# First convolution tap of the up-projection on ScalarE, with VectorE working on three successive tiles in one round

## The diff under test

ScalarE makes the first tap with its scale and bias for gate and value. VectorE's round j now adds the halves of tile j, makes the later two taps of tile j-1 and the product of tile j-2; the last round makes up what is left. The banks are given back by the product instead of the sum of the halves. GpSimd's low part comes one round later, and the copy of the halves waits for its buffer by a semaphore of its own.

```diff
@@ -214,10 +214,12 @@
         self.half, self.halves = self.sb("second_half", [P, 2, 2, EXT]), []
         self.half_ready = self.sem("second_half_ready")
 
-    def copy_half(self, act, R, n, width, scale=1.0, tiles=2):
+    def copy_half(self, act, R, n, width, scale=1.0, tiles=2, reuse=None):
 
         i = len(self.halves)
-        if i >= 2:
+        if reuse:
+            act.wait_ge(*reuse)
+        elif i >= 2:
             before, name = self.halves[i - 2]
             before.wait_freed(act, name)
         self.halves.append((R, n))
@@ -2026,8 +2028,8 @@
     rs = g.sb("x3_rstd", [P, LOC], ctx=ctx)
     gcol = g.sb("norm_final_col", [P, KT], ctx=ctx)
     landed = {n: g.sem(f"{n}_landed") for n in ("conv_state", "conv_weight", "conv_bias", "norm_final")}
-    gap_r, news_r, conv_r, silu_r, ff_r, ahi_r, alo_r, x3_r, sq_r, xg_r, rs_r, y_r = (g.sem(n) for n in (
-        "gap_filled", "new_conv_ready", "conv_steps", "silu_done", "ffn_product_ready", "ffn_hi_ready",
+    taken_r, first_tap_r, gap_r, news_r, conv_r, silu_r, ahi_r, alo_r, x3_r, sq_r, xg_r, rs_r, y_r = (g.sem(n) for n in (
+        "conv_in_ready", "first_tap_done", "gap_filled", "new_conv_ready", "conv_steps", "silu_done", "ffn_hi_ready",
         "ffn_lo_ready", "x3_ready", "x3_squares_ready", "x3_gained", "x3_rstd_ready", "y_ready"))
     out_r = g.results_out
     names = [f"U{j}" for j in range(FT)] + [f"D{j}{h}" for j, h in DOWN_ORDER] + ["YN"]
@@ -2054,26 +2056,42 @@
 
         @block.scalar
         def _(act):
+            def first_tap(j):
+                act.wait_ge(gap_r, j + 1)
+                for h in range(2):
+                    ins = act.activation(conv_sums(R, j)[:, h, :], ext[:, j % 2, h, 0:LOC], ACT.Identity,
+                                         bias=cb[:, j, h:h + 1], scale=cw[:, j, h, 0:1])
+                ins.then_inc(first_tap_r, 1)
+
             def silu(j):
-                act.wait_ge(conv_r, 6 * j + 5)
+                act.wait_ge(conv_r, 4 * j + 3)
                 if j >= 2:
-                    act.wait_ge(ff_r, j - 1)
+                    R.wait_freed(act, f"U{j - 2}")
                 act.activation(sl[:, j % 2, :], conv_sums(R, j)[:, 0, :], ACT.Silu).then_inc(silu_r, 1)
 
             def high(j):
-                act.wait_ge(ff_r, j + 1)
+                R.wait_freed(act, f"U{j}")
                 act.activation(parts[:, j, 0, :], ff[:, j % 2, :], ACT.Copy).then_inc(ahi_r, 1)
             g.round_w(act, SLAB_AT["WO", 3] + AHEAD)
+            for n in ("conv_weight", "conv_bias"):
+                act.wait_ge(landed[n], 16)
+            last = FT - 1
             for j in range(FT):
-                g.copy_half(act, R, f"U{j}", EXT)
+                g.copy_half(act, R, f"U{j}", EXT, reuse=(taken_r, j - 1) if j >= 2 else None)
                 if j:
-                    silu(j - 1)
+                    first_tap(j - 1)
                 if j >= 2:
-                    high(j - 2)
+                    silu(j - 2)
+                if j >= 3:
+                    high(j - 3)
+                if j == last:
+                    first_tap(last)
+                    silu(last - 1)
+                    high(last - 2)
                 g.round_w(act, SLAB_AT["UP", j] + AHEAD)
-            high(FT - 2)
-            silu(FT - 1)
-            high(FT - 1)
+            silu(last)
+            high(last - 1)
+            high(last)
             for i, (j, h) in enumerate(DOWN_ORDER):
                 g.copy_half(act, R, f"D{j}{h}", LOC, tiles=1)
                 if i < len(DOWN_ORDER) - 1:
@@ -2094,36 +2112,37 @@
             def taken(j):
 
                 if j >= 2:
-                    dve.wait_ge(conv_r, 6 * (j - 1))
+                    dve.wait_ge(first_tap_r, j - 1)
+                    dve.wait_ge(conv_r, 4 * (j - 1))
                     dve.wait_ge(news_r, j - 1)
-                g.add_halves(dve, R, f"U{j}", ext[:, j % 2], EXT)
-
-            def conv(j):
-                e = ext[:, j % 2]
-                dve.wait_ge(gap_r, j + 1)
-                for tap in range(3):
+                a, b = g.halves_of(dve, R, f"U{j}", EXT)
+                dve.tensor_tensor(ext[:, j % 2], a, b, ALU.add).then_inc(taken_r, 1)
+
+            def later_taps(j):
+                dve.wait_ge(first_tap_r, j + 1)
+                for tap in (1, 2):
                     for h in range(2):
                         c = conv_sums(R, j)[:, h, :]
-                        src, w = e[:, h, tap:tap + LOC], cw[:, j, h, tap:tap + 1]
-                        if tap:
-                            dve.wait_ge(conv_r, 6 * j + (2 * tap - 1 if h == 0 else 2 * tap))
-                            ins = dve.scalar_tensor_tensor(c, src, w, c, ALU.mult, ALU.add)
-                        else:
-                            ins = dve.tensor_scalar(c, src, w, cb[:, j, h:h + 1], ALU.mult, ALU.add)
-                        ins.then_inc(conv_r, 1)
+                        if tap == 2:
+                            dve.wait_ge(conv_r, 4 * j + 1 + h)
+                        dve.scalar_tensor_tensor(c, ext[:, j % 2, h, tap:tap + LOC], cw[:, j, h, tap:tap + 1], c,
+                                                 ALU.mult, ALU.add).then_inc(conv_r, 1)
 
             def product(j):
                 dve.wait_ge(silu_r, j + 1)
-                dve.wait_ge(conv_r, 6 * j + 6)
+                dve.wait_ge(conv_r, 4 * j + 4)
                 if j >= 2:
                     dve.wait_ge(alo_r, j - 1)
-                dve.tensor_tensor(ff[:, j % 2, :], sl[:, j % 2, :], conv_sums(R, j)[:, 1, :], ALU.mult)\
-                    .then_inc(ff_r, 1)
+                R.freed(dve.tensor_tensor(ff[:, j % 2, :], sl[:, j % 2, :], conv_sums(R, j)[:, 1, :], ALU.mult), f"U{j}")
             g.rest_w_dve(dve, SLAB_AT["WO", 3] + AHEAD)
             for j in range(FT):
                 taken(j)
-                conv(j)
                 if j:
+                    later_taps(j - 1)
+                if j >= 2:
+                    product(j - 2)
+                if j == FT - 1:
+                    later_taps(j)
                     product(j - 1)
                 g.rest_w_dve(dve, SLAB_AT["UP", j] + AHEAD)
             product(FT - 1)
@@ -2160,12 +2179,14 @@
             pool.wait_ge(landed["conv_state"], 16)
             for j in range(FT):
                 e = ext[:, j % 2]
-                R.wait_freed(pool, f"U{j}")
+                pool.wait_ge(taken_r, j + 1)
                 pool.tensor_copy(e[:, :, GAP], cst[:, j]).then_inc(gap_r, 1)
                 pool.tensor_copy(news[:, j, :, 0:2], e[:, :, OWN:OWN + HALO])
                 pool.tensor_copy(news[:, j, :, 2:4], e[:, :, EXT - 2:EXT]).then_inc(news_r, 1)
-                if j >= 2:
-                    low(j - 2)
+                if j >= 3:
+                    low(j - 3)
+                if j == FT - 1:
+                    low(FT - 3)
                 g.rest_w(pool, SLAB_AT["UP", j] + AHEAD)
             low(FT - 2)
             low(FT - 1)
```

## The computation

```python
def _conv_ffn(h, conv_prev, w_up, conv_w, conv_b, w_down):
    u = h @ w_up
    L = u.shape[1]
    ext = jnp.concatenate([conv_prev.astype(u.dtype), u], axis=1)
    c = conv_b + sum(conv_w[j] * ext[:, j:j + L] for j in range(FFN_CONV))
    gate, val = jnp.split(c, 2, axis=-1)
    return (jax.nn.silu(gate) * val) @ w_down, ext[:, -(FFN_CONV - 1):]
```

## The kernel as it stood

| what | value |
|---|---|
| median of 3 runs | 1112.75 us (1107.79 to 1115.48) |
| profiled execution: time, span of the slowest core | 1115.28 us, 1113.1 us (core 1) |
| busy over the span: TensorE, VectorE, ScalarE, GpSimd | 88%, 52%, 40%, 42% |
| up-projection, 980 to 1000 us: TensorE, VectorE, ScalarE, GpSimd busy | 17.81, 18.85, 10.90, 13.92 us of 20 |
| granted TensorE clock there; DMA | 1.00; 222 GB/s |
| one tile on ScalarE there: rounding, copy of halves, high part, silu | 1901, 402, 328, 293 ns |
| on VectorE: sum of halves, each first tap, each later tap, product, remainder | 452, 428, 367, 298, 2040 to 2160 ns |
| on GpSimd: three copies, low part, remainder | 3 x 187, 472, 2393 ns |

### Its profile

One profiled execution on the slowest core, in us unless ns is written; L12 is line 12 of the kernel. 1 busy time (PEld: TensorE's weight loads), 2 busy tenths in 40 slices (PEclk: granted clock), 3 DMA queues, 4 the chain that ended last, 5 costly groups with the idle time before them and its releaser, 6 DMA issues. The chain is left out here.

```text
span 1113.1 us, 17829 instructions; the slowest of 8 cores (1098.2 to 1113.1 us)
## 1 busy us (share of the span) xinstructions
PE 984.5 (88%) x7522; PEld 934.4 (84%) x7522; DVE 579.1 (52%) x692; ACT 442.0 (40%) x577; POOL 466.9 (42%) x313
## 2 busy tenths in 40 slices
PE   5079998999989999899986968999999886988896
PEld 2079998999989999899976868998999886988796
DVE  5700523116132351314434898650469697799986
ACT  6411122402224114222425843431666455555544
POOL 0428313242225121421203667631377664566663
PEclk9999998999999999999997979896999898999989
DMA  8534122210222102131108715341577574566563
GB/s 262 104 108 138 50 82 81 81 49 18 83 81 92 54 8 113 39 91 49 39 11 272 266 60 190 116 151 74 190 247 256 200 264 152 195 225 225 175 201 109
DMA packets 31556, 144.73 MB, mean 130 GB/s; under 512 B 6080, under 2 KB 12224, under 8 KB 17654
## 3 DMA queue, kind: packets, MB, share of 16 engines
q1 hardware_dynamic: 25782, 130.53, 35.1%
q0 software_dynamic: 4032, 11.96, 3.7%
q10 hardware_dynamic: 1664, 1.11, 0.3%
HBM read 134.67 MB, written 8.91 MB: 129 GB/s over the span
## 5 line engine op out<-in xcount | busy, mean ns | idle before, releaser
L279 POOL TENSOR_TENSOR weight_lo<-weight_stage,weight_hi 128x1024 fp32r<-128x1024 f32 (+2 forms) x65 | 220.8, 3397 | 313.6 <-ACT weight_hi L273 313.6
L343 PE MATMUL banks<-weight_hi,h_hi 128*128 128x256 f32 x800 | 228.6, 286 | 0.0
L345 PE MATMUL banks<-weight_hi,h_lo 128*128 128x256 f32 x800 | 224.7, 281 | 0.0
L344 PE MATMUL banks<-weight_lo,h_hi 128*128 128x256 f32 x800 | 223.6, 279 | 0.0
L343 PEld LDWEIGHTS banks<-weight_hi,h_hi 128*128 128x128 f32 x800 | 150.4, 188 | 1.5 <-issue 0.8
L344 PEld LDWEIGHTS banks<-weight_lo,h_hi 128*128 128x128 f32 x800 | 151.3, 189 | 0.1
L345 PEld LDWEIGHTS banks<-weight_hi,h_lo 128*128 128x128 f32 x800 | 150.6, 188 | 0.0
L273 ACT ACTIVATE weight_hi<-weight_stage 128x2048 fp32r<-128x2048 f32 (+1 forms) x65 | 119.8, 1844 | 39.1 <-DMA weight_stage<-in_weights 18.9
L307 PE MATMUL banks<-h_hi,weight_hi 128*128 128x348 f32 (+2 forms) x256 | 84.0, 328 | 45.3 <-PEq L382 33.2
L325 PE MATMUL banks<-own_h_parts,weight_hi 128*128 128x292 f32 x266 | 81.1, 383 | 19.5 <-POOL weight_lo L279 8.3
L307 PEld LDWEIGHTS banks<-h_hi,weight_hi 128*128 128x128 f32 x256 | 51.5, 201 | 46.9 <-issue 34.2
(11 more groups left out here) (390 smaller groups left out, 2471.7 us busy)
## 6 DMA issues: line engine op xcount, KB each, us to landing
weight_stage<-in_weights SPq DMA_DIRECT2D x76, 1024.0 KB, 5.2
weight_stage_late<-in_weights SPq DMA_DIRECT2D x18, 1024.0 KB, 5.3
weight_stage<-in_weights SPq DMA_DIRECT2D x12, 704.0 KB, 4.8
x_t<-in_x_t SPq DMA_DIRECT2D x8, 521.0 KB, 11.1
cached_k_t<-in_cache_k_t POOLq DMA_DIRECT2D x4, 1024.0 KB, 7.4
cached_v<-in_cache_v POOLq DMA_DIRECT2D x4, 1024.0 KB, 8.3
weight_stage_late<-in_weights SPq DMA_DIRECT2D x4, 704.0 KB, 5.2
scratch_bias_row<-bias_rows SPq DMA_DIRECT2D x1, 1536.0 KB, 11.2
```

What stands on the lines that cost most here:

```text
L279: return eng.tensor_tensor(self.low[slot][:, part], self.stage[slot][:, part], self.high[high][:, part].bitcast(F32), ALU.subtract)
L343: pe.matmul(out, xh[:, k, rows], wh[:, k, :], start=(k == 0), stop=False)
L344: pe.matmul(out, xh[:, k, rows], wl[:, k, :], start=False, stop=False)
L345: ins = pe.matmul(out, xl[:, k, rows], wh[:, k, :], start=False, stop=(k == KT - 1))
```

## On the chip

Faster: a run takes 0.65% less time than it did.

| | before | after |
|---|---|---|
| median, 13 runs each | 1113.04 us | 1105.5 us |
| ratio to the kernel before | | 0.9935, 95% interval 0.9914 to 0.9957 |
| profiled execution: time, span, slowest core | 1115.28, 1113.1 us, core 1 | 1107.0, 1104.9 us, core 4 |
| up-projection, first to last sum of halves (21 rounds), by core | 98.7 to 98.9 us on all eight | 86.9 to 87.1 us on cores 0, 2, 3, 5, 6; 89.9 (core 4), 90.2 (core 1), 96.3 (core 7) |
| last sum of halves to end of the last low part | 4.9 us | 8.3 us (7.5 on cores 1 and 7) |

By the ratio the kernel is 7.2 us faster (1113.04 x 0.0065). The ratio leaves out one of the 13 runs after, of 1196.66 us, in which one die ran at a granted clock of 0.80 to 0.84, the other at 0.93 to 0.96.

What follows compares the result with a forecast made beforehand. The prediction took the up-projection round to be bound by GpSimd's chain and remainder, then VectorE's; VectorE going first would save 10 us over 18 tiles, the tail give back about 1, from 1113 us to 1103.5 us, range 1098 to 1114.

Steps and rivals of the forecast that it cites:

- the binding chain: Up-projection round: sum of halves, gap copies, low part and remainder (2.40 us) on GpSimd, then VectorE's remainder; first taps beside it.
- the remainders exclude each other: Up-projection: VectorE's remainder takes 2.10 us ending 1.08 us behind GpSimd's; started first, 1.23 us, and GpSimd's stretches to 3.43.
- the reason given for VectorE's lead: Up-projection: ScalarE's round grows to some 3.5 us, both remainders wait for its rounding, and VectorE reacts sooner and goes first.
- The forecast's sum: Up-projection: 18 tiles save 0.57 us each, 10 us; the tail, two tiles' taps behind the last sum, gives back about 1.
- The forecast's way to no change: Up-projection: GpSimd's remainder stays first, the round stays at 4.7 us and the time at 1113 us; within 1% given 0.52.
- The forecast's way to slower: ScalarE reloads its table between linear tap and silu: two 1.28 us loads, round 6.1 us, 30 us more, 1143 us; slower 0.08.

## Afterwards

### Why the prediction was right, and where it missed

The main cause: VectorE and GpSimd each make half of a weight slab's remainder, the two instructions shut each other out, and the round over three tiles lets VectorE's go first. Before, GpSimd's came first, VectorE's ended 1.08 us behind it in every round with a full slab, and GpSimd then idled 1.52 us until VectorE had made the next sum of halves; a round took 4.70 us on the mean (98.75 us over 21 rounds). After, VectorE's takes 1.2 to 1.6 us for a full slab between two of GpSimd's, GpSimd has no pause, and the round is 4.14 us (86.95 us over 21 rounds) on the five cores where this held throughout.

- Forecast 1103.5 us, a gain of 9; measured 1105.5, a ratio of 0.9935 (0.9914 to 0.9957), 7.2 us. The side was right and the range of 1098 to 1114 us held; that the number came so close is partly luck, as two terms of the sum were off in opposite directions (below).
- The forecast said that the first taps (0.77 us a tile on VectorE) lie beside the binding chain. That was right. With the first tap given back to VectorE and everything else of the change kept, the ratio was 0.9917 (0.9885 to 0.9949), no smaller a gain. With the tap on ScalarE, the round over three tiles kept and GpSimd's remainder forced first, the kernel was slower than before (1.0045).
- That the remainders exclude each other was right: VectorE's takes 1.23 us alone, and 3.05 to 3.12 us when it asks two microseconds before GpSimd is done. The Trainium skill's page "SBUF — State Buffer", section "Who interferes with whom", says that a VectorE instruction with two inputs in SBUF contends with a GpSimd instruction that reads SBUF. The trace agrees: the remainder, with two such inputs, is held up, and the later taps, with one input in PSUM, take 1.19 us under GpSimd's remainder in the kernel before and 1.20 us where GpSimd stood idle (the same kernel with VectorE's remainder forced ahead).
- Wrong was the reason given for VectorE's lead: that the first taps make ScalarE's round longer, so that both remainders wait for its rounding and VectorE reacts sooner. This starts the order in the first rounds (953.50 against 953.55 us). Once that has settled GpSimd doesn't wait (busy for all of 980 to 1000 us on core 4); VectorE, when the rounding is there, slips in among its short copies or right behind its remainder. And the longer round of ScalarE isn't needed: with the tap back on VectorE its remainder led in all 21 rounds on every core. What the order needs is that the taps are a tile behind the sum: GpSimd fills a tile's gap only behind its own remainder when VectorE leads, and the taps wait for that gap. With VectorE's remainder forced ahead in the kernel before, where the taps follow their own sum, VectorE waited 2.23 us a round for the gap and the kernel took 1138.0 us beside 1116.5.
- The forecast's sum (the rounds save 10 us, the longer tail costs 1) had both terms too small, and the errors nearly cancel: 8.4 us net on five cores, against 9. The rounds gave 11.8 us on five cores (98.75 to 86.95), not 10: the 18 rounds ahead of the last three fell from 4.80 to 4.15 us each, where the forecast took 4.77 to 4.2, and the last three, with narrower slabs, gave 0.1 us. The tail gave back 3.4 us (4.9 to 8.3 from the last sum to the last low part), not 1: the last gap waits for GpSimd's remainder, and behind it ScalarE's rounding, another remainder (2.45 us) and two low parts (1.52 us) stand in one chain before TensorE can go on. With the first tap back on VectorE that stretch was still 7.8 us, so most of it comes with the round over three tiles.
- The forecast's way to no change, GpSimd staying first, was given as a case for the whole kernel. It happened on single cores: in the profiled execution three of eight fell back to it, for 2.4 to 8.5 us more from the first sum to the last low part than the five others, and core 7 gained nothing in the stage (103.8 against 103.7 us). What that costs the slowest core is not settled: with VectorE's lead forced no core fell back (87.2 to 87.6 us), and the ratio of 0.9931 can't be told from 0.9935.
- The forecast's way to slower, that ScalarE reloads its table between the linear tap and the silu of every tile, didn't come: there is one load of 1.28 us in the stage.

Left open: why a core falls back. On each of the three cores VectorE's request came 0.01 to 0.02 us ahead of GpSimd's third and last short copy (1000.76 against 1000.78 us on core 4, 976.75 against 976.76 on core 7, 1021.31 against 1021.33 on core 1) and lost to it, to the low part and to the next remainder. Most requests in that place came 0.05 to 0.09 us ahead of the third copy and got in; two that came 0.01 us ahead got in as well (992.38 us on core 4, 968.36 on core 7), so the distance alone doesn't decide. That the first taps put the request there, by making the rounding later, fits the kernel with the tap back on VectorE, where no core fell back in one execution, but was not tried further.

### What to carry to other kernels

A busy engine may be partly waiting for another one: compare an instruction's duration with the shortest of the same shape, and see whether its end keeps a fixed distance to the end of the other engine's. Here the order of two instructions, with the round that allows it, was worth 0.56 us a round (4.70 to 4.14), and taking 0.77 us of taps a round off VectorE gave nothing that could be measured. Before forcing an order, look at what else the delayed engine does behind its long instruction; taking consumers a round later is what made the good order possible.

### What was not expected of the hardware

A waiting VectorE instruction can be passed by several GpSimd instructions that follow each other closely: a remainder that started at 1000.76 by its record waited through a copy, a low part of 0.50 us and a remainder of 2.41 us and took 4.10 us, while in most rounds it got in behind the one GpSimd instruction that was running. After such a slip one core kept the slower order for three rounds and two to the end of the stage; on the first it ended when GpSimd had to wait 0.53 us for ScalarE's rounding and both could start together.
